# Two modulation sums of the first attention as rows, an earlier weight split in the recurrent mixer, and a last norm without GpSimd

## The chip, the cores and the metric

The kernel runs on one core of one Trainium2 chip. The metric is device time in microseconds (us), from the start of the program to its end. The core has a matmul engine (TensorE, PE in the rows; its weight loads are PEld), a vector engine (VectorE, DVE), a scalar engine for activations (ScalarE, ACT), a general engine (GpSimd, POOL) and a queue engine for transfers (SyncE, SP). They run side by side and meet at semaphores.

## What is computed

The reference runs two networks of two layers over 256 tokens of width 1024, all in fp32. The first has a differential attention (its keys include a context of 256 tokens) beside a Fourier mixer, a SwiGLU, a conformer convolution and a second SwiGLU. The second has a gated linear recurrence (RG-LRU), a shared key/value projection, a block attention and a last RMSNorm. Cut to what the change touches:

```python
def rmsnorm(x, g):
    y = x * lax.rsqrt(jnp.mean(x * x, axis=-1, keepdims=True) + EPS)
    return y * g

# first network: six vectors of 1024 from the conditioning vector c
mod_l = jnp.split((silu_c @ ada_w[i] + ada_b[i])[:, None, :], 6, axis=-1)
x = x + mod_l[2] * y_l
x = x + mod_l[5] * swiglu(modulate(rmsnorm(x, ffn_norm_g[i]), mod_l[3], mod_l[4]), ...)

# recurrent mixer of the second network
u, g = jnp.split(h @ w_in, 2, axis=-1)
r = jax.nn.sigmoid(_block_diag(u, w_a) + b_a)
gi = jax.nn.sigmoid(_block_diag(u, w_x) + b_x)
log_a = -RG_C * r * jax.nn.softplus(-lam)
b_in = jnp.sqrt(-jnp.expm1(2.0 * log_a)) * (gi * u)
hs = scan(a, b_in)
y = (hs * jax.nn.silu(g)) @ w_out

# the very end
return _rmsnorm(x, final_norm_g)
```

## The kernel before

**Dense layers.** A weight matrix comes in units of 128x2048, which SP loads into six landing buffers. ACT rounds a unit to its high part `w_hi` (`split_hi`, L735), DVE makes the low part `w_lo` (`split_lo`, L1342), and PE does three products for each tile: high by high, low by high, high by low (L2228, L2229, L2230, in `half`). Activations have the same two parts, `xT_hi` and `xT_lo`. There are three buffers for the parts, so a split waits until the unit three earlier has been used.

**Jobs.** Each of the vectors of modulation (shift, scale, gate) is a job. POOL loads its weights into `a_land` (L564), DVE multiplies them by the conditioning vector and accumulates into `job_sum`, 128 partitions x 1024 (`job_units`, L1356 and L1359), and PE adds up over the partitions. Job 1 is the shift and job 2 the scale of the first SwiGLU. There are two ways to add up:

- `job_reduce` (L2293 to L2301), for jobs 1 and 2 only: eight matmuls, each with a 128x128 piece of `job_sum` stationary and one column of ones moving. The result is already spread over partitions as columns, and DVE adds the bias (`job_cols`, L1373).
- `job_sums` (L2303 to L2312), for the others: four matmuls with 32 columns of ones stationary and 256 columns of `job_sum` moving. The result is a row. ACT copies it (`job_copy`, L751), PE turns it with two transposes (`job_turn`, L2333 to L2338), and DVE adds the bias (`job_cols`, L1376).

`job_product` (L2326) is a third way, in which PE multiplies the weights itself; job 3 uses it.

**First attention.** The order is written out by hand on each engine. PE does `scores(0)`, `job_reduce(1)`, a wait for DVE's `job_cols(1)`, `scores(1)`, `turn_heads(3)` (transposes of rotated queries, keys and context keys into banks that ACT empties with copies, L899) and products for late values. Then come rounds n = 0 to 11: PE does `scores(n + 2)` (L2481), transposes of the difference of probabilities (`turn_diff`, L2493) and its product with the values (`diff_v`, L2506). DVE finds row maxima (L1640) and makes the difference (L1729 to L1734), ACT the exponentials (L950). `job_reduce(2)` stands at the end of round 4, the wait for its `job_cols(2)` in round 6 on PE, and `job_cols(2)` itself in round 5 on DVE.

**Output projection.** `out_chunk` follows: half of a unit's products, the Fourier products (L2570), further products, transposes of the last heads (`turn_heads_out`, L2472), the first part of `job_product(3)`, and further products.

**Recurrent mixer.** The input projection has four chunks of two units. Behind the third, ACT copies its rows (`rg_rows(2)`, L1150), does the last two groups of gate activations (`rg_sigmoids(6)` and `(7)`, L1170), splits unit `base + 8`, which is the first of the output projection, loads a table of functions and takes square roots (L1206). DVE forms eight products of gate and input (L2082), then the low part of unit `base + 8`, then the states: a product (L2097) and a scan along the tokens (L2044) for each of eight pieces. The state is multiplied by the gate (L2107) and split into high (ACT) and low (DVE, L2089) for the output projection.

**Last norm.** For each of two tiles of 128 tokens ACT squares and sums (L767), DVE adds the two halves (L1461) and applies 1/1024 and epsilon (L1462), POOL raises to the power -1/2 (`pow_tiles`, L556), and DVE scales (`last_rows`, L2212). The result leaves by DMA.

## Time and profile before

| what | value |
|---|---|
| median of three runs | 931.82 us (931.39 to 933.19) |
| the profiled execution | 932.24 us, of which the span of the profile is 930.6 |
| PE busy | 889.6 us, 96% |
| DVE busy | 715.8 us, 77% |
| ACT busy | 466.6 us, 50% |
| POOL busy | 138.3 us, 15% |
| chain that ended last | PE 71%, DVE 15%, issue 5%, ACT 4%, DMA 3%, POOL 1% |
| DMA | 229.37 MB, mean 246 GB/s |

The difference between the execution's own time and the span, 1.64 us, lies around the program and belongs to no instruction. The chain is the path of work that ended last, followed back from the last instruction; a share of PE in it is time in which PE's own work was what the end waited for. A row of the timeline gives the start of a run of like instructions, its length, the engine and line, and in brackets how long the engine had been idle before it and what released it.

### The profile page before, as it was taken

To read this page: it belongs to the slowest core of one execution; us is meant where nothing else is said; L and a number is where in the kernel's file an instruction comes from. 1 tells how busy PE (TensorE), PEld (TensorE's weight loads), DVE (VectorE), ACT (ScalarE), POOL (GpSimd) and SP (SyncE) were. 2 spreads that over 40 slices of the span, in tenths; PEclk is the share of its full clock that TensorE was granted. 3 is DMA by queue.
4 is the path that set the end of the run, shared out by engine and by line. 5 is a ranking of instruction groups with operands and counts; after the bars stand their busy time and mean duration, and the time that the engine had idled before them with its cause. 6 is when DMAs were issued, how large, how long until landed. Compare 5 with 4: busy or idle time off the path is not lost.

```text
span 930.6 us, 12515 instructions
## 1 busy us (share of the span) xinstructions
PE 889.6 (96%) x4411; PEld 703.1 (76%) x4411; DVE 715.8 (77%) x1060; ACT 466.6 (50%) x778; POOL 138.3 (15%) x204
## 2 busy tenths in 40 slices
PE   3999999999999999999999999999999999999996
PEld 1688766777888888778777888888877877878874
DVE  1598689688767768889788778668799889976674
ACT  2462348665444444473385444444455776545761
POOL 0011130415000120032201311111010200101000
PEclk9999999999999999999999999999999999999998
DMA  9997844278998898657646898898857455795001
GB/s 348 384 380 250 284 158 154 82 275 299 403 343 276 309 335 274 240 187 248 232 153 231 305 334 300 278 337 289 291 203 248 148 191 183 271 357 185 23 24 45
DMA packets 121325, 229.37 MB, mean 246 GB/s; under 512 B 8699, under 2 KB 64734, under 8 KB 121274
## 3 DMA queue, kind: packets, MB, share of 16 engines
q1 hardware_dynamic: 94800, 141.57, 43.3%
q0 software_dynamic: 24304, 86.49, 26.4%
q10 hardware_dynamic: 2170, 0.64, 0.3%
q8 instruction: 30, 0.49, 0.2%
q14 instruction: 21, 0.17, 0.1%
HBM read 227.60 MB, written 1.08 MB: 246 GB/s over the span
## 4 chain that ended last, share of the span: by engine, by line
PE 71%; DVE 15%; issue 5%; ACT 4%; DMA 3%; POOL 1%; SPq 0%; ACTq 0%; DVEq 0%; POOLq 0%
PE bank L2228 20%; PE bank L2230 20%; PE bank L2229 20%; DVE w_lo L1342 3%; PE bank L2904 2%; DMA x<-x_dram 1%; DVE job_sum L1359 1%; DMA w_land<-ev_w_in_dram 1%; DVE w_lo L1473 1%; PE bank L2679 1%; PE bank L2481 1%; PE bank L2506 1%; ACT w_hi L735 1%; DVE x L1424 1%; PE bank L2311 1%
## 5 line engine op out<-in xcount | busy, mean ns | idle before, releaser
L2228 PE MATMUL bank<-w_hi,xT_hi 128*128 128x512 f32 x784 | 314.7, 401 | 6.3 <-DVE xT_lo L1486 2.3
L2230 PE MATMUL bank<-w_hi,xT_lo 128*128 128x512 f32 x784 | 306.3, 391 | 0.0
L2229 PE MATMUL bank<-w_lo,xT_hi 128*128 128x512 f32 x784 | 305.8, 390 | 0.0
L1342 DVE TENSOR_TENSOR w_lo<-w_land,w_hi 128x2048 fp32r<-128x2048 f32 x107 | 245.4, 2297 | 77.8 <-ACT w_hi L735 77.6
L735 ACT ACTIVATE w_hi<-w_land 128x2048 fp32r<-128x2048 f32 x107 | 204.4, 1915 | 106.0 <-PE bank L2230 97.6
L2228 PEld LDWEIGHTS bank<-w_hi,xT_hi 128*128 128x128 f32 x784 | 147.6, 188 | 44.3 <-issue 8.7
L2230 PEld LDWEIGHTS bank<-w_hi,xT_lo 128*128 128x128 f32 x784 | 147.3, 188 | 31.7
L2229 PEld LDWEIGHTS bank<-w_lo,xT_hi 128*128 128x128 f32 x784 | 147.8, 188 | 27.9
L1359 DVE SCALAR_TENSOR_TENSOR job_sum<-a_land,silu_c,job_sum 128x1024 f32<-128x1024 f32 x112 | 144.8, 1293 | 6.7 <-DMA a_land<-ada_w_dram 2.2
L2228 PE MATMUL bank<-w_hi,hT_hi 128*128 128x512 f32 x164 | 64.9, 396 | 0.2 <-DVE w_lo L1342 0.2
L2230 PE MATMUL bank<-w_hi,hT_lo 128*128 128x512 f32 x164 | 63.9, 390 | 0.0
L2229 PE MATMUL bank<-w_lo,hT_hi 128*128 128x512 f32 x164 | 63.8, 389 | 0.0
L564 POOL DMA_DIRECT2D a_land<-ada_w_dram x40 | 29.1, 728 | 227.3 <-DVE job_sum L1359 209.1
L1046 ACT ACTIVATE silu_g<-bank 128x256 f32<-128x256 f32 x38 | 12.5, 381 | 64.1 <-PE bank L2230 64.1
L1050 ACT ACTIVATE hT_hi<-bank 128x512 fp32r<-128x512 f32 x20 | 12.0, 599 | 63.0 <-PE bank L2679 61.7
L564 POOL DMA_DIRECT2D a_land<-mod_w_dram x24 | 17.2, 719 | 145.1 <-DVE job_sum L1359 127.3
L2228 PEld LDWEIGHTS bank<-w_hi,hT_hi 128*128 128x128 f32 x164 | 30.8, 188 | 10.0 <-issue 3.3
L1814 DVE TENSOR_TENSOR hid<-silu_g,bank 128x256 f32<-128x256 f32 x44 | 16.7, 416 | 25.4 <-ACT silu_g L1046 23.3
L767 ACT ACTIVATE sq_half<-x 128x512 f32<-128x512 f32 x24 | 15.1, 630 | 41.3 <-DVE x L1424 34.5
L2230 PEld LDWEIGHTS bank<-w_hi,hT_lo 128*128 128x128 f32 x164 | 30.8, 188 | 6.6
L2229 PEld LDWEIGHTS bank<-w_lo,hT_hi 128*128 128x128 f32 x164 | 30.8, 188 | 6.1
L1473 DVE TENSOR_TENSOR w_lo<-w_land,w_hi 128x1024 fp32r<-128x1024 f32 x28 | 33.9, 1217 | 0.0
(368 smaller groups left out, 1155.6 us busy)
## 6 DMA issues: line engine op xcount, KB each, us to landing
w_land<-ffn_w_dram SPq DMA_DIRECT2D x132, 512.0 KB, 5.8
a_land<-ada_w_dram POOLq DMA_DIRECT2D x40, 1024.0 KB, 6.0
a_land<-mod_w_dram POOLq DMA_DIRECT2D x24, 1024.0 KB, 6.3
w_land<-od_pw_w_dram SPq DMA_DIRECT2D x24, 512.0 KB, 4.6
w_land<-ev_w_in_dram SPq DMA_DIRECT2D x20, 512.0 KB, 10.6
w_land<-ada_w_dram SPq DMA_DIRECT2D x16, 512.0 KB, 9.9
a_land<-kv_mod_w_dram POOLq DMA_DIRECT2D x8, 1024.0 KB, 6.9
w_land<-rg_w_in_dram SPq DMA_DIRECT2D x16, 512.0 KB, 5.6
```

Source lines behind the costliest of these rows:

```text
L564: pool.dma_start(a_land[j % 2][:, :].rearrange("p (k n) -> p k n", k=2), kview(w)[:, 2 * j:2 * j + 2, bass.ds(col, D)]).then_inc(a_landed[ ...
L735: act.activation(w_hi[PLACE[u]][:, :], w_land[n % N_LAND][:, :], ACT.Copy).then_inc(s_hi, 1)
L767: act.activation(sq_half[:, n % 2, :], x[:, t, 512 * c:512 * c + 512], ACT.Square, accum_out=ss[:, 2 * t + c:2 * t + c + 1]).then_inc(sem( ...
L1046: act.activation(silu_g[:, t, :], bank[t][:, 0:256], ACT.Silu).then_inc(sem("silu_g"), 1)
L1342: dve.tensor_tensor(w_lo[PLACE[u]][:, :], w_land[n % N_LAND][:, :], w_hi[PLACE[u]][:, :].bitcast(F32), ALU.subtract).then_inc(s_lo, 1)
L1359: ins = dve.scalar_tensor_tensor(out=job_sum[:, :], in0=w, scalar=silu_c[:, c, n:n + 1], in1=job_sum[:, :], op0=ALU.mult, op1=ALU.add)
L1473: return dve.tensor_tensor(w_lo[PLACE[u]][:, cols], w_land[n % N_LAND][:, cols], w_hi[PLACE[u]][:, cols].bitcast(F32), ALU.subtract)
L1814: dve.tensor_tensor(hid[:, t, :], silu_g[:, t, :], bank[t][:, 256:512], ALU.mult).then_inc(sem("hid"), 1)
L2228: pe.matmul(dst, hi, whi, start=start, stop=False)
L2229: pe.matmul(dst, hi, wlo, start=False, stop=False)
L2230: return pe.matmul(dst, lo, whi, start=False, stop=stop)
L2904: ins = pe.matmul(bank[6 + g % 2][:, 256 * e:256 * e + 256], rg_w[n][:, h, k, P * e:P * e + P], uc[:, 2 * h + k, :], start=k == 0, stop=k ...
```

## The change

**In the first attention**, `job_reduce` is gone; jobs 1 and 2 go by `job_sums`, `job_copy`, `job_turn` and `job_cols`, into the second half of bank 5. Job 1 keeps its place behind `scores(0)`: `job_sums(1)` stands there, `job_turn(1)` behind `scores(1)`, and the wait for `job_cols(1)` moves from `scores(1)` to the second group of transposes in `turn_heads(3)`, which writes bank 5. ACT copies the row ahead of the key copies, into a tile of its own (`job_rows1`). Job 2 leaves the rounds: `job_sums(2)` stands in `out_chunk` ahead of the Fourier products, `job_turn(2)` ahead of `turn_heads_out`, ACT's copy behind the last head, and DVE's `job_cols(2)` behind the last `heads_normed`.

**In the recurrent mixer**, ACT splits unit `base + 8` ahead of the last two groups of gate activations, and DVE makes its low part between the sixth and the seventh of the eight gate products.

**In the last norm**, DVE only adds the two halves; ACT takes the square root with scale 1/1024 and bias epsilon, and DVE the reciprocal, for each tile. POOL has nothing to do there. A square root of one column, whose result is overwritten, is put on ACT ahead of the last copies of the block attention's output.

```diff
 def rows_upto(q):
-    return sum(p not in (1, 2) for p in range(q + 1))
+    return q + 1
...
+        job_rows1 = place("job_rows1", [P, 256], S1 + 5 * KB)
...
+        last_std = small("last_std", [P, NT])
...
-        JOB_COLS = {1: bank[3], 2: COLS}
-        JOB_ROWS = {9: bank[4]}
+        JOB_ROWS = {1: bank[5], 2: bank[5], 9: bank[4]}
...
+        def rows_of(q):
+            return job_rows1 if q == 1 else job_rows
+
+        def turned_rows(q):
+            return bank[5][:, 256:512] if q in (1, 2) else COLS[:, 0:256]
...
             load_row("final_norm_g_2", last_gate, "last_g_in")
-            pow_tiles("n_last")
...
@@ ACT, job_copy @@
-                elif q == 3:
+                elif q == 2:
                     act.wait_ge(sem("gate_out"), gate_stored("out"))
...
-                act.activation(job_rows[:, :], src[:, 256:512], ACT.Copy).then_inc(s_rows, 1)
+                act.activation(rows_of(q)[:, :], src[:, 256:512], ACT.Copy).then_inc(s_rows, 1)
...
+                if c == 4:
+                    job_copy(1)
                 if c >= 1:
                     turns(c - 1)
...
             head_out(len(ITS) - 1)
+            job_copy(2)
             full_hi("sub", o_full, xT_hi, range(4, HEADS), 4)
...
+            def last_deviation(t):
+                act.wait_ge(*seen("ms", "n_last", t + 1))
+                act.activation(last_std[:, t:t + 1], ms[:, t:t + 1], ACT.Sqrt, scale=1.0 / D,
+                               bias=eps_col[:, 0:1]).then_inc(sem("rstd"), 1)
...
-                if stage != "out":
+                if stage == "att_out":
+                    half_squares(after, residual_steps, (0, 1), tiles_first=True)
+                    last_deviation(0)
+                    half_squares(after, residual_steps, (2, 3), tiles_first=True)
+                    last_deviation(1)
+                elif stage != "out":
                     half_squares(after, residual_steps, (0, 1, 2), tiles_first=True)
-                if stage == "att_out":
-                    half_squares(after, residual_steps, (3,), tiles_first=True)
...
             rg_rows(2)
+            split_hi(base + 8)
             rg_sigmoids(6)
             rg_sigmoids(7)
-            split_hi(base + 8)
...
             split_hi(base + 10)
+            act.wait_ge(sem("filled"), 5)
+            act.activation(last_std[:, 0:1], eps_col[:, 0:1], ACT.Sqrt)
             act.wait_ge(s_used, base + 8)
             for m in range(2, 6):
                 out_hi(m)
@@ DVE, job_cols @@
-                dve.wait_ge(*((s_sums, q + 1) if q < 3 else (s_red, at(turned_upto(q), i, 1))))
+                dve.wait_ge(s_red, at(cols_upto(q), i, 1))
...
-                if q < 3:
-                    dve.tensor_tensor(dst, JOB_COLS[q][:, 0:KT], bias, ALU.add).then_inc(s_cols, 1)
-                    return
-                turned = COLS[:, 0:256].rearrange("p (b g r) -> p g b r", b=2, g=4)[:, :, :, 0]
+                turned = turned_rows(q).rearrange("p (b g r) -> p g b r", b=2, g=4)[:, :, :, 0]
...
+                elif stage == "n_last":
+                    dve.tensor_tensor(mean_sq, ss[:, 2 * t:2 * t + 1], ss[:, 2 * t + 1:2 * t + 2], ALU.add).then_inc(sem("ms"), 1)
...
+            def last_reciprocal(t):
+                dve.wait_ge(*seen("rstd", "n_last", t + 1))
+                link(dve.reciprocal(rstd[:, t:t + 1], last_std[:, t:t + 1]))
...
-                if n == 5:
-                    job_cols(2)
...
             heads_normed(2, 4, HEADS)
+            job_cols(2)
...
             for k in range(KT):
+                if k == 6:
+                    split_lo(base + 8)
                 dve.wait_ge(sem("rg_sig"), rg_sigs(1, k))
...
-            split_lo(base + 8)
...
             tile_mean("n_last", 1, 4)
-            dve.wait_ge(*seen("rstd", "n_last", 2))
+            last_reciprocal(1)
             last_rows(1, slice(0, D // 2))
@@ PE @@
-            def job_reduce(q):
...
-                    ins = pe.transpose(COLS[:, P * b:P * b + P], job_rows[:, P * b:P * b + P], ident[:, :])
+                    ins = pe.transpose(turned_rows(q)[:, P * b:P * b + P], rows_of(q)[:, P * b:P * b + P], ident[:, :])
...
+                        if n == 9:
+                            pe.wait_ge(s_cols, cols_upto(1))
...
             scores(0)
-            job_reduce(1)
-            pe.wait_ge(s_cols, cols_upto(1))
+            job_sums(1)
+            pe.wait_ge(sem("in_act"), 6)
             scores(1)
+            job_turn(1)
             turn_heads(3)
...
-                if n == 6:
-                    pe.wait_ge(s_cols, cols_upto(2))
...
-                if n == 4:
-                    pe.wait_ge(sem("in_act"), 10)
-                    job_reduce(2)
...
                 half(u, 0, xT_hi, xT_lo, banks, None, "sub", (0,))
+                job_sums(2)
                 pe.wait_ge(sem("d_o"), len(ITS) - 1)
...
                 half(u, 0, xT_hi, xT_lo, banks, None, None, (1,), (0, 1))
+                job_turn(2)
                 turn_heads_out(range(4, HEADS))
                 job_product(3, 0)
```

How the instructions of an engine stand, at three places. Line numbers of the changed kernel are its own: L2322 is `job_sums`, L2348 `job_turn`, L2494 the scores, L2440 the transposes of `turn_heads`, L2580 the Fourier products and L2249 to L2251 the three products.

PE from `scores(0)` on, before:

```order
L2481 MATMUL bank<-kT,qT 128x512 [waits v_lat,rot]
L2481 MATMUL bank<-kT,qT 128x512
L2300 MATMUL bank<-ones,job_sum 128x1 [waits in_act,job_rows,job_step]
L2300 MATMUL bank<-ones,job_sum 128x1 x7
L2481 MATMUL bank<-kT,qT 128x512 [waits job_cols]
L2481 MATMUL bank<-kT,qT 128x512
L2427 MATMUL bank<-ident,rot 128x128 [waits turn_out,rot]
L2427 MATMUL bank<-ident,rot 128x128
L2427 MATMUL bank<-ident,rot 128x128 [waits turn_out,rot]
L2427 MATMUL bank<-ident,rot 128x128
L2427 MATMUL bank<-ident,k_ctx 128x128 [waits turn_out,in_act]
```

and in the changed kernel:

```order
L2494 MATMUL bank<-kT,qT 128x512 [waits v_lat,rot]
L2494 MATMUL bank<-kT,qT 128x512
L2322 MATMUL bank<-job_sum,ones 32x256 [waits job_rows,job_cols,job_step]
L2322 MATMUL bank<-job_sum,ones 32x256 x3
L2494 MATMUL bank<-kT,qT 128x512 [waits in_act]
L2494 MATMUL bank<-kT,qT 128x512
L2348 MATMUL bank<-ident,job_rows_86 128x128 [waits job_rows]
L2348 MATMUL bank<-ident,job_rows_86 128x128
L2440 MATMUL bank<-ident,rot 128x128 [waits turn_out,rot]
L2440 MATMUL bank<-ident,rot 128x128
L2440 MATMUL bank<-ident,rot 128x128 [waits job_cols,turn_out,rot]
L2440 MATMUL bank<-ident,rot 128x128
```

The wait for `job_cols` has moved from the second scores (L2481) to the second group of transposes (L2440), and the eight one-column products have become four products and two transposes.

PE at the Fourier products of the output projection, before:

```order
L2230 MATMUL bank<-w_hi_56,xT_lo 128x512
L2570 MATMUL bank<-ftT,four_g 128x256 [waits d_o]
L2570 MATMUL bank<-ftT,four_g 128x256 x3
L2228 MATMUL bank<-w_hi_56,xT_hi 128x512
L2229 MATMUL bank<-w_lo_59,xT_hi 128x512
L2230 MATMUL bank<-w_hi_56,xT_lo 128x512
L2228 MATMUL bank<-w_hi_56,xT_hi 128x512
L2229 MATMUL bank<-w_lo_59,xT_hi 128x512
L2230 MATMUL bank<-w_hi_56,xT_lo 128x512
L2472 MATMUL bank<-ident,o_tok 128x128 [waits xn]
L2472 MATMUL bank<-ident,o_tok 128x128 x3
```

and in the changed kernel:

```order
L2251 MATMUL bank<-w_hi_56,xT_lo 128x512
L2322 MATMUL bank<-job_sum,ones 32x256 [waits job_rows,job_cols,job_step]
L2322 MATMUL bank<-job_sum,ones 32x256 x3
L2580 MATMUL bank<-ftT,four_g 128x256 [waits d_o]
L2580 MATMUL bank<-ftT,four_g 128x256 x3
L2249 MATMUL bank<-w_hi_56,xT_hi 128x512
L2250 MATMUL bank<-w_lo_59,xT_hi 128x512
L2251 MATMUL bank<-w_hi_56,xT_lo 128x512
L2249 MATMUL bank<-w_hi_56,xT_hi 128x512
L2250 MATMUL bank<-w_lo_59,xT_hi 128x512
L2251 MATMUL bank<-w_hi_56,xT_lo 128x512
L2348 MATMUL bank<-ident,job_rows 128x128 [waits job_rows]
```

The four products of `job_sums(2)` stand ahead of the Fourier products, and the two transposes of `job_turn(2)` stand ahead of those of the heads.

DVE in the recurrent mixer, at the gate products, the low part `w_lo_60` of unit `base + 8` and the states, before:

```order
L2073 SCALAR_TENSOR_TENSOR x<-x,rstd,gate 128x1024
L2078 SCALAR_TENSOR_TENSOR b_seq<-y_full,b_seq 128x256 [waits rg_a2] x8
L2082 SCALAR_TENSOR_TENSOR i_gate<-i_gate,uc 128x256 [waits rg_sig] x8
L1342 TENSOR_TENSOR w_lo_60<-w_land_49,w_hi_57 128x2048 [waits w_hi]
L2097 TENSOR_TENSOR i_gate<-i_gate,b_seq 128x256 [waits rg_iu,rg_sqrt] x2
L2044 SCALAR_TENSOR_TENSOR uc<-r_gate,i_gate 128x256 [waits rg_b]
```

and in the changed kernel (L2104 are the gate products, L1359 the low part, L2118 and L2064 the states):

```order
L2093 SCALAR_TENSOR_TENSOR x<-x,rstd,gate 128x1024
L2098 SCALAR_TENSOR_TENSOR b_seq<-y_full,b_seq 128x256 [waits rg_a2] x8
L2104 SCALAR_TENSOR_TENSOR i_gate<-i_gate,uc 128x256 [waits rg_sig] x6
L1359 TENSOR_TENSOR w_lo_60<-w_land_49,w_hi_57 128x2048 [waits w_hi]
L2104 SCALAR_TENSOR_TENSOR i_gate<-i_gate,uc 128x256 [waits rg_sig] x2
L2118 TENSOR_TENSOR i_gate<-i_gate,b_seq 128x256 [waits rg_iu,rg_sqrt] x2
L2064 SCALAR_TENSOR_TENSOR uc<-r_gate,i_gate 128x256 [waits rg_b]
```

The low part has moved ahead of the last two gate products.

## Rows read from the trace of the kernel before

**Rows 1.** Windows; per stretch: length, busy us of each engine, granted clock, DMA.
```profile
core 0: us, PE busy (x) PEld busy (x) DVE busy (x) ACT busy (x) POOL busy (x), PEclk, DMA share, GB/s
116.00:120.00 4.00, 3.69 (x13) 1.68 (x13) 3.28 (x8) 0.80 (x3) 0.00 (x0) 0.57 0.54 216
120.00:925.00 805.00, 787.59 (x3910) 627.37 (x3908) 637.97 (x935) 421.88 (x712) 127.75 (x182) 1.00 0.68 236
172.00:178.00 6.00, 6.00 (x29) 4.99 (x28) 2.40 (x7) 1.69 (x7) 1.57 (x2) 1.00 0.22 83
```

**Rows 2.** Timeline, first attention: start, us, engine, line, operation, [idle before <-releaser].
```profile
112.91 1.13 PE L2481 MATMUL bank<-kT,qT 64*128 64x512 f32 x4
...
113.97 1.95 PE L2300 MATMUL bank<-ones,job_sum 128*128 128x1 f32 x16
...
115.95 0.17 DVE L1373 TENSOR_TENSOR mcol<-bank,pcol 128x8 f32<-128x8 f32 x1 [4.29 <-PE bank L2300]
...
116.18 1.97 PE L2481 MATMUL bank<-kT,qT 64*128 64x512 f32 x4 [0.26 <-DVE mcol L1373]
...
118.80 0.81 ACT L899 ACTIVATE kT<-bank 128x256 f32<-128x256 f32 x2 [8.21 <-PE bank L2427]
...
119.93 0.48 PE L2228 MATMUL bank<-w_hi,ctxT_hi 128*128 128x512 f32 x1
```

**Rows 3.** Timeline, PE: job sums of job 0, transposes of a later job.
```profile
90.69 0.64 PE L2311 MATMUL bank<-job_sum,ones 128*32 128x256 f32 x8
...
249.07 0.38 PE L2337 MATMUL bank<-ident,job_rows 128*128 128x128 f32 x2
```

**Rows 4.** Groups by line and form: DVE's reciprocals of one column.
```profile
L2185 DVE RECIPROCAL rsum<-esum 128x1 f32<-128x1 f32 x16 | 2.6, 161 | 0.2 <-ACT ap__186 L1270 0.2
```

**Rows 5.** Timeline, rounds of the first attention.
```profile
149.12 1.84 PE L2300 MATMUL bank<-ones,job_sum 128*128 128x1 f32 x16
...
152.12 1.29 DVE L1640 TENSOR_REDUCE mx<-bank 128x1 f32<-128x512 f32 x2 [0.34 <-PE bank L2481]
```

**Rows 6.** Timeline, output projection of the first attention.
```profile
178.01 0.60 PE L2472 MATMUL bank<-ident,o_tok 128*128 128x128 f32 x4
...
179.18 0.81 ACT L774 ACTIVATE xT_hi<-o_full 128x256 fp32r<-128x256 f32 x2 [5.35 <-DVE o_full L1407]
```

**Rows 7.** Timeline, recurrent mixer.
```profile
742.04 1.09 ACT L1150 ACTIVATE rg_tok<-bank 128x512 f32<-128x512 f32 x2 [1.23 <-PE bank L2230]
...
745.50 0.84 ACT L1170 ACTIVATE i_gate<-bank,half_bias 128x256 f32<-128x256 f32 x2 [0.89 <-PE bank L2904]
...
746.00 0.79 DVE L2082 SCALAR_TENSOR_TENSOR i_gate<-i_gate,uc 128x256 f32<-128x256 f32 x2 [0.94 <-ACT i_gate L1170]
...
746.23 1.92 ACT L735 ACTIVATE w_hi<-w_land 128x2048 fp32r<-128x2048 f32 x1
...
748.16 1.28 ACT L1206 ACT_TABLE_LOAD   x1
...
748.17 2.29 DVE L1342 TENSOR_TENSOR w_lo<-w_land,w_hi 128x2048 fp32r<-128x2048 f32 x1 [1.38 <-ACT w_hi L735]
...
749.45 2.57 ACT L1206 ACTIVATE b_seq<-b_seq 128x256 f32<-128x256 f32 x8
...
750.38 0.75 DVE L2097 TENSOR_TENSOR i_gate<-i_gate,b_seq 128x256 f32<-128x256 f32 x2
...
764.62 0.47 PE L2228 MATMUL bank<-w_hi,xT_hi 128*128 128x512 f32 x1 [1.01 <-DVE xT_lo L2089]
```

**Rows 8.** Timeline: a square root of one column (conv stage), then the program's end.
```profile
458.58 0.20 ACT L1120 ACTIVATE rln<-eps_col 128x1 f32<-128x1 f32 x1
...
902.85 1.21 ACT L1292 ACTIVATE xT_hi<-bank 128x256 fp32r<-128x256 f32 x4 [1.44 <-PE bank L3038]
...
905.00 0.39 PE L2228 MATMUL bank<-w_hi,xT_hi 128*128 128x512 f32 x1
...
923.72 0.16 DVE L1461 TENSOR_TENSOR ms<-ss 128x1 f32<-128x1 f32 x1 [0.79 <-ACT sq_half L767]
...
924.73 1.41 DVE L2212 SCALAR_TENSOR_TENSOR xn<-x,rstd,last_gate 128x512 f32<-128x512 f32 x2 [0.66 <-POOL rstd L556]
```

More of the change, by code:

```diff
@@ L86, in rows_upto @@
 def rows_upto(q):
-    return sum(p not in (1, 2) for p in range(q + 1))
+    return q + 1
 def cols_upto(q):
     return sum(p not in ROW_ONLY for p in range(q + 1))
-def turned_upto(q):
-    return sum(p not in ROW_ONLY and p > 2 for p in range(q + 1))
 STAGES = [("in", 10), ("out", 4), ("ffn0", 3 * FCH), ("pw1", 8), ("pw2", 4), ("ffn1", 3 * FCH),
@@ L1795, in dense_residual @@
                     dve.wait_ge(sem("last_g_in"), 16)
-                    dve.wait_ge(*seen("rstd", after, 1))
+                    last_reciprocal(0)
                     return left
@@ L2291, in gate_mid @@
                 return mid
-            def job_reduce(q):
-                pe.wait_ge(s_step, 8 * q + 8)
-                pe.wait_ge(*((s_rows, 1) if q == 1 else (s_cols, cols_upto(q - 1))))
-                if q == 1:
-                    pe.wait_ge(sem("in_act"), 6)
-                for k in range(KT):
-                    ins = pe.matmul(JOB_COLS[q][:, k:k + 1], job_sum[:, k * P:k * P + P], ones[:, 0:1], start=True, stop=True)
-                ins.then_inc(s_sums, 1)
             def job_sums(q, i=None):
```

## The prediction

> **What bounds the kernel now.** I read the windows first: in the 805 us between 120 and 925 us the matmul engine PE is busy for 787.59 us, at a granted clock of 1.00 (the higher of its two levels, 2.4 GHz) [rows 1]. What the reader is to see there is that nothing but PE can set the pace over any length of time. So the end moves only by what PE executes, by what PE waits for, and by the tail behind PE. The one stretch in the middle of the program with a lower clock is 116 to 120 us, with a mean of 0.57 [rows 1]: that is half rate (1.2 GHz) for 4 x 0.43 / 0.5 = 3.4 us. The change touches this very place. Then I read the timeline at each place that the diff names, for the wait that ends last there.
>
> **Part A, job 1 between scores(0) and scores(1).** Before, from the start of the one-column products at 113.97 to the first projection product at 119.93, PE spends 5.96 us: 1.95 on the 16 one-column records, 0.26 waiting for VectorE (DVE) to add the bias, 1.97 on scores(1), and the remaining 1.8 on the transposes of turn_heads(3) [rows 2]. scores(0), the same work at full clock, occupies PE for 113.97 - 112.91 = 1.06 [rows 2], so scores(1) pays 0.9 for the clock.
> After, four products with a constant 32-column operand take the place of eight one-column ones. The same form for job 0 took 0.64 [rows 3]; I count 0.6, as its end overlaps the next matmul. scores(1) no longer waits for DVE and counts 1.06. The two added transposes took 0.38 including the pipeline's tail [rows 3]; I count 0.25. turn_heads(3) at full clock: its eight records of the same shape elsewhere take about 1.2 (twice the 0.60 of [rows 6]), but its third and fourth pair wait for ScalarE (ACT) to empty a bank, two copies of 0.40 each [rows 2]: about 0.3 + 0.1 + 0.8 + 0.35 = 1.55. Its second pair now waits for the bias addition (0.17 on DVE) behind the transposes; the first pair (0.3) covers most of it, so I add 0.05. Together 0.6 + 1.06 + 0.25 + 1.55 + 0.05 = 3.5 instead of 5.96: **-2.4**.
> Covers: ACT's added copy of the row (0.40, as one of the two copies of the same form at 118.80) falls in 8.21 us in which ACT stood idle [rows 2] and under scores(1). If ACT were late, job_turn would wait, up to 0.4. DVE's bias addition stays ahead of the row maxima and starts at about the time it does now, 115.95 [rows 2], since the row it needs is turned at 113.97 + 0.6 + 1.06 + 0.25 = 115.9.
> Bounds: if the clock falls here after all, scores(1) and the transposes keep the half rate, and the gain is 1.95 + 0.26 - 0.6 - 0.25 - 0.05 - 0.2 (ACT copy partly uncovered) = 1.1. If turn_heads(3) takes the bare 1.2, it is 2.75.
>
> **Part B, job 2 taken out of the rounds.** Before, its 16 records hold PE for 1.84, and the scores after them come late: DVE idles 0.34 before the row maxima, and did the bias addition (0.17 as for job 1) just ahead of that [rows 5]. PE's 1.84 is mostly cover, since DVE sets the pace of a round; I count 0.44 of the 0.5 as gained. The same work now stands in the output projection, where PE is busy for 6.00 of the 6 us from 172 to 178 [rows 1]; there it is paid in full: 0.6 + 0.25 = 0.85. ACT's row copy falls into a gap of 5.35 in which ACT waited for DVE, and DVE, which waited for PE's transposes, does its addition ahead of them [rows 6]. job_product(3), behind it on PE, now waits for DVE's bias addition; the four transposes in between (0.60 [rows 6]) cover 0.17 and two semaphore hops. Net **+0.4**. Bounds: +0.35 if all 0.5 is gained in the rounds, +1.0 if nothing is and the records cost their whole durations (0.64 + 0.38).
>
> **Part C, the split of unit rg_in+8.** PE stands idle for 1.01 at 764.62, waiting for DVE's low part of the gated state [rows 7]. That chain runs back over DVE without a break to 748.17, where DVE has waited 1.38 for ACT's high part of a weight unit, which ACT began at 746.23 behind the last sigmoids [rows 7]. After, ACT begins it behind rg_tok, at 742.04 + 1.09 = 743.13, and ends at 745.05; the two sigmoid groups (0.84 each) follow to 746.73. DVE does its first six i_gate products to about 746.3, the low part (2.29) to 748.6, the last two (0.79) to 749.4, and starts the states at 749.4 instead of 750.38 [rows 7]. ACT's square roots begin at 746.73 + 1.28 for the table load = 748.0 instead of 749.45, so they do not take the place of the wait. PE's last gate products wait for sigmoid groups that stay ahead of the moved split. **-1.0**, capped by PE's own 1.01. From below it is 0, if the state was PE's or ACT's to give.
>
> **Part D, the last norm.** On the second tile the path from DVE's mean square at 923.72 to the last scaling at 924.73 [rows 8] is: addition 0.16, a second DVE operation, POOL's power, two hops. From the end of the addition that is 0.85. After: a hop, ACT's square root on 128x1 (0.20, as the same form at 458.58), a hop, DVE's reciprocal (0.16) [rows 4, 8]. With 0.05 a hop and 0.03 behind the reciprocal: 0.49. **-0.35**, bounds -0.2 and -0.45. POOL is out of it.
> The square root needs another table. The change has it loaded by a dummy square root ahead of the copies at 902.85. ACT stands idle there for 1.44 [rows 8]; the load (1.28 [rows 7]) and a dummy of 0.20 end 0.05 late. PE needs that product only at 905.00 [rows 8], and the first of the four copies (1.21 / 4 = 0.3) with DVE's subtraction behind it (0.4, as its other operations on 128x256 [rows 7]) and two hops is done 0.8 after 902.85: 1.3 of slack, so I cost it at nothing. The table load at 748.16 follows the operation before it at once, and the square roots start as it ends [rows 7]: a switch costs 1.28 and no more.
> The Trainium skill ("ScalarE: Activation LUTs", What ACT_TABLE_LOAD costs) says otherwise and against this change: 1283 ns for the load plus a drain of about 1380 ns at every switch. By that the dummy would end 1.4 later, the first low part would come about 0.1 late for PE, and the sum would be 0.1 higher; the load at 748.16 agrees with the 1283 ns and shows no drain.
>
> **Sum.** -2.4 + 0.4 - 1.0 - 0.35 = -3.35. Behind A, B and C the kernel is bound by PE, so each shift goes through to the end. The profiled execution took 932.24; the median of the runs is 931.82, 0.42 below. The sum gives 928.9 from the one and 928.5 from the other: I say **928.7**.
>
> **The rivals.** First, *the clock falls here after all*, or the fall is a chance of the profiled run. Rows against a link with the work: the second burst of 16 one-column products, at 149.12, was followed by no fall [rows 5, 1]. Then A gives 1.1, the sum is -2.05, and the time 930.0 between the two bases. 0.12.
> Second, *C moves the wait only*: the last words of the chain may be PE's (transposes of the gate) or ACT's (its Silu). Then C is 0, the sum -2.35, 929.7. Against it stands DVE's unbroken chain. 0.09.
> Third, on the other side, *the clock falls at the work that B lengthens*: job sums, the Fourier products, transposes and one-column products follow each other there on PE, which sets the pace. Half rate costs 0.5 per us. To pass +1.86 (0.2%) from -3.35 it takes 10.4 us at half rate there, three falls of the 3.4 us seen [rows 1]; with the fall at A kept as well it takes 7.8. With 9 us and A at 1.1: -2.05 + 4.5 = +2.45, 934.5. For it: these are short products like those before the fall of now. Against it: the same stretch holds 1.00 today. 0.05.
> Fourth, *a new wait eats A*: scores(1) hides neither ACT's copy nor the bias, so that A is near -1.5 and B near +1.0. Sum -1.85, 930.2. 0.06.
>
> **How the numbers follow.** Forecast 0.68, the rivals 0.12, 0.09, 0.05 and 0.06. A measurement of this kernel can tell about 0.2%, 1.86 us, from no change: below 929.96 is faster. The forecast and the second rival are faster (0.77), and so is somewhat under half of the first, which lies on the bound (0.05); less 0.02 for the forecast's tail that gives 0.80. The rest of the first, the fourth and that tail are the same (0.15), and the third is slower (0.05). Range: below, all parts at their good ends, -2.75 + 0.35 - 1.0 - 0.45 = -3.85, and the median as base: 928.0, less 0.4 for the scatter of the runs (the lowest is 0.43 under the median): 927.6. Above, the first and the fourth rival with some scatter: 930.8.
>
> **What would show it.** In the profile after: clock 1.00 from 113 to 121 and PE's first late projection 3.5 us after the job sums (A; at half clock, the first rival). The row maxima of the seventh round without the wait of 0.34, and the stretch from the first output product to the one-column products of job 3 longer by 0.85 (B). No idle of PE of 1.01 before the first rg_out product with a late half (C; an idle left there, the second rival). ACT's square root and a reciprocal of DVE between the last mean and the last scaling, within 0.5 (D), and PE without a gap at 905. I am wrong if the time is above 930.8, above all if the clock row is 1.00 everywhere and the time still does not fall.

## The result

| | before | changed |
|---|---|---|
| median | 932.33 us (931.39 to 933.63, 6 runs) | 927.06 us (926.29 to 928.64, 6 runs) |
| profiled execution | 932.24 us, span 930.6 | 926.29 us, span 924.6 |

The ratio is 0.9943, with a 95% interval of 0.9933 to 0.9953: the change takes 5.3 us off, 0.57%. Forecast were 3.35 us and 928.7, with a range of 927.6 to 930.8. The time lies below that range. The profiled execution of the changed kernel is the fastest of its six, 0.8 under the median, so the two traces lie 6.0 us apart where the medians lie 5.3 apart.

### The profile after

The page's first and fourth part in the changed kernel:

```profile
PE 886.5 (96%) x4399; PEld 699.8 (76%) x4399; DVE 715.3 (77%) x1060; ACT 469.7 (51%) x784; POOL 137.5 (15%) x202
...
PE 70%; DVE 17%; issue 4%; ACT 4%; DMA 3%; SPq 0%; POOL 0%; ACTq 0%; DVEq 0%; POOLq 0%
```

PE is busy for 3.1 us less of a span that is 6.0 us shorter. About half of the gain is therefore not in PE's work at all.

To find where the rest went, I compared the starts of the same instruction in the two traces, at points where one part of the change is over and the next not begun:

| instruction, place | before | changed | shift |
|---|---|---|---|
| PE, `scores(0)` | 112.91 | 112.93 | +0.02 |
| PE, first late projection | 119.93 | 117.54 | -2.39 |
| PE, difference transposes of round 2 | 137.13 | 134.41 | -2.72 |
| DVE, first heads for the output projection | 170.11 | 167.14 | -2.97 |
| DVE, first residual behind the projection | 186.85 | 184.87 | -1.98 |
| DVE, low part of a unit before the recurrence | 726.76 | 724.61 | -2.15 |
| DVE, low part of a unit in the second network | 828.54 | 824.87 | -3.67 |
| DVE, last scaling of the second tile | 924.73 | 920.79 | -3.94 |
| end of the span | 930.6 | 924.6 | -6.0 |

Read downwards, A gave 2.41 up to the late projection; 0.33 came up to round 2; B gave 0.25 in the rounds and cost 0.99 in the projection; 0.17 came by drift in the middle, where nothing is changed; C gave 1.52; D's path gave 0.29 (and 0.02 between). Behind the last scaling, where the sum had no term, another 2.0 went.

The 0.33 is not A's. It lies in two of DVE's accumulations of `job_sum`, of which the second started late before the change. In the kernel before, in the changed kernel, and in a kernel with A as before (`d_only`, see the experiments):

```profile
131.55 2.96 DVE L1359 SCALAR_TENSOR_TENSOR job_sum<-a_land,silu_c,job_sum 128x1024 f32<-128x1024 f32 x2
...
129.19 2.60 DVE L1376 SCALAR_TENSOR_TENSOR job_sum<-a_land,silu_c,job_sum 128x1024 f32<-128x1024 f32 x2
...
132.95 2.60 DVE L1370 SCALAR_TENSOR_TENSOR job_sum<-a_land,silu_c,job_sum 128x1024 f32<-128x1024 f32 x2
```

Before, GpSimd adds a bias row, for which it had waited for a transfer, from 132.12 to 133.43, in the middle of the two. In `pool_memset`, whose first attention is the changed one, such an addition stands there too (131.69 to 132.43), and the two take 3.14. So this piece goes with the moment of a transfer; that the addition holds DVE is read from these times, no run tests it.

**Part A.** Timeline of the first attention in the changed kernel, and its windows (granted clock third from the end of a row):

```profile
113.99 0.64 PE L2322 MATMUL bank<-job_sum,ones 128*32 128x256 f32 x8
...
114.56 1.13 PE L2494 MATMUL bank<-kT,qT 64*128 64x512 f32 x4
...
114.69 0.39 ACT L754 ACTIVATE job_rows<-bank 128x256 f32<-128x256 f32 x1 [4.08 <-PE bank L2322]
...
115.62 0.44 PE L2348 MATMUL bank<-ident,job_rows 128*128 128x128 f32 x2
...
115.89 0.92 PE L2440 MATMUL bank<-ident,rot 128*128 128x128 f32 x4
...
116.09 0.17 DVE L1390 TENSOR_TENSOR mcol<-bank,pcol 128x8 f32<-128x8 f32 x1 [4.41 <-PE bank L2348]
...
117.54 0.48 PE L2249 MATMUL bank<-w_hi,ctxT_hi 128*128 128x512 f32 x1
```

```profile
116.00:120.00 4.00, 3.71 (x20) 2.66 (x19) 3.80 (x9) 1.54 (x4) 0.00 (x0) 1.00 0.54 213
120.00:920.00 800.00, 784.24 (x3893) 624.13 (x3891) 636.32 (x931) 423.42 (x714) 126.98 (x180) 1.00 0.68 237
```

From the first product of the sums to the late projection are 3.55 us, against the 5.96 of [rows 2]; 3.5 were forecast. The row copy is over at 115.08, ahead of the transposes. The clock stays at 1.00, where [rows 1] had 0.57.

**Part B.** PE in the changed kernel at the round without the burst, and in the output projection:

```profile
149.05 0.65 PE L2506 MATMUL bank<-ident,diff 128*128 128x128 f32 x4 [1.40 <-DVE diff L1755]
...
172.02 0.64 PE L2322 MATMUL bank<-job_sum,ones 128*32 128x256 f32 x8
172.59 1.99 PE L2580 MATMUL bank<-ftT,four_g 128*128 128x256 f32 x8
...
175.82 0.38 PE L2348 MATMUL bank<-ident,job_rows 128*128 128x128 f32 x2
```

Where the burst of [rows 5] had stood, PE now idles for 1.40 waiting for DVE. The 1.84 that left PE had been almost all cover.

**Part C.** ACT, DVE and PE of the changed kernel, the places of [rows 7]:

```profile
740.85 1.91 ACT L738 ACTIVATE w_hi<-w_land 128x2048 fp32r<-128x2048 f32 x1
...
743.87 2.29 DVE L1359 TENSOR_TENSOR w_lo<-w_land,w_hi 128x2048 fp32r<-128x2048 f32 x1
...
746.74 0.76 DVE L2118 TENSOR_TENSOR i_gate<-i_gate,b_seq 128x256 f32<-128x256 f32 x2
...
761.27 0.39 PE L2249 MATMUL bank<-w_hi,xT_hi 128*128 128x512 f32 x1
```

The low part no longer waits for ACT, and the product at 761.27 (764.62 before) no longer waits for DVE.

**Part D.** The last norm's second tile in the changed kernel, and the dummy square root with its table:

```profile
920.07 0.16 DVE L1475 TENSOR_TENSOR ms<-ss 128x1 f32<-128x1 f32 x1 [0.79 <-ACT sq_half L770]
920.27 0.29 ACT L1017 ACTIVATE last_std<-ms,eps_col 128x1 f32<-128x1 f32 x1 [0.23 <-DVE ms L1475]
920.59 0.16 DVE L1483 RECIPROCAL rstd<-last_std 128x1 f32<-128x1 f32 x1 [0.36 <-ACT last_std L1017]
920.79 1.42 DVE L2233 SCALAR_TENSOR_TENSOR xn<-x,rstd,last_gate 128x512 f32<-128x512 f32 x2
```

```profile
897.77 1.28 ACT L1337 ACT_TABLE_LOAD   x1
...
899.07 0.20 ACT L1337 ACTIVATE last_std<-eps_col 128x1 f32<-128x1 f32 x1
899.20 1.21 ACT L1307 ACTIVATE xT_hi<-bank 128x256 fp32r<-128x256 f32 x4
```

From the end of the addition to the scaling are 0.56 instead of 0.85; the square root with its scale and bias took 0.29, not 0.20. The table load cost nothing: the copies at 899.20 stand 3.65 earlier than at 902.85, as everything around them does, and no drain shows behind the load.

**The closing.** The page counts drains and semaphore instructions as no work, so they stand neither in the busy time nor in the timeline. They are in the view of one source line: here the line at which the program ends, with an engine's queue, instruction, count, duration in ns (least, median, greatest) and start in us. Before:

```profile
L215 POOLq EVENT_SEMAPHORE  x2: 17/17/17, 930.4 to 930.5; - x2
...
L215 POOLq DRAIN  x1: 6232/6232/6232, 924.1 to 924.1; - x1
...
L215 SPq COMPARE_BRANCH  x1: 38/38/38, 928.2 to 928.2; - x1
L215 SPq DRAIN  x1: 7/7/7, 928.3 to 928.3; - x1
```

and in the changed kernel:

```profile
L210 POOLq EVENT_SEMAPHORE  x2: 17/17/17, 924.4 to 924.5; - x2
L210 POOLq DRAIN  x1: 6697/6697/6697, 891.6 to 891.6; - x1
...
L210 SPq COMPARE_BRANCH  x1: 38/38/38, 924.2 to 924.2; - x1
L210 SPq DRAIN  x1: 7/7/7, 924.4 to 924.4; - x1
```

SyncE waits there until the output has landed (its branch), and POOL's semaphore instruction then opens the closing barrier. Before, SyncE is ready at 928.3, and POOL's drain, begun at its last power, runs until 924.1 + 6.2 = 930.3. Only then comes the barrier, at 930.4: 2.0 us in which nothing else is pending. In the changed kernel POOL's drain is over at 898.3, and the barrier follows SyncE at once.

### The profile page after: what moved, and what is told of

Read it like the earlier page. It is cut to its first block, busy times and chain, and to the rows that moved or that the text cites. A ratio compares the mean times of both kernels' runs of the same rounds, so it can differ in the third digit from the quotient of the medians.

```text
span 924.6 us, 12495 instructions
## 1 busy us (share of the span) xinstructions
PE 886.5 (96%) x4399; PEld 699.8 (76%) x4399; DVE 715.3 (77%) x1060; ACT 469.7 (51%) x784; POOL 137.5 (15%) x202
## 3 DMA queue, kind: packets, MB, share of 16 engines
HBM read 227.60 MB, written 1.08 MB: 247 GB/s over the span
## 4 chain that ended last, share of the span: by engine, by line
PE 70%; DVE 17%; issue 4%; ACT 4%; DMA 3%; SPq 0%; POOL 0%; ACTq 0%; DVEq 0%; POOLq 0%
PE bank L2249 20%; PE bank L2251 20%; PE bank L2250 20%; DVE w_lo L1359 3%; DVE job_sum L1376 1%; DMA x<-x_dram 1%; DVE w_lo L1494 1%; DMA w_land<-ev_w_in_dram 1%; PE bank L2915 1%; DVE mx L1661 1%; PE bank L2690 1%; PE bank L2322 1%; ACT w_hi L738 1%; DVE x L1438 1%; ACT xfull L1147 1%
## 5 line engine op out<-in xcount | busy, mean ns | idle before, releaser
L2249 PE MATMUL bank<-w_hi,xT_hi 128*128 128x512 f32 x784 | 314.7, 401 | 5.2 <-DVE xT_lo L1507 2.2
L2251 PE MATMUL bank<-w_hi,xT_lo 128*128 128x512 f32 x784 | 306.3, 391 | 0.0
L1359 DVE TENSOR_TENSOR w_lo<-w_land,w_hi 128x2048 fp32r<-128x2048 f32 x107 | 245.4, 2296 | 76.7 <-ACT w_hi L738 76.5
L2249 PEld LDWEIGHTS bank<-w_hi,xT_hi 128*128 128x128 f32 x784 | 147.5, 188 | 42.7 <-issue 7.2
L2251 PEld LDWEIGHTS bank<-w_hi,xT_lo 128*128 128x128 f32 x784 | 147.3, 188 | 31.9
L2249 PE MATMUL bank<-w_hi,hT_hi 128*128 128x512 f32 x164 | 64.9, 396 | 0.1
L2251 PE MATMUL bank<-w_hi,hT_lo 128*128 128x512 f32 x164 | 64.0, 390 | 0.0
L2249 PEld LDWEIGHTS bank<-w_hi,hT_hi 128*128 128x128 f32 x164 | 30.8, 188 | 9.9 <-issue 3.3
L2251 PEld LDWEIGHTS bank<-w_hi,hT_lo 128*128 128x128 f32 x164 | 30.8, 188 | 6.6
```

The source lines that it names most:

```text
L1359: dve.tensor_tensor(w_lo[PLACE[u]][:, :], w_land[n % N_LAND][:, :], w_hi[PLACE[u]][:, :].bitcast(F32), ALU.subtract).then_inc(s_lo, 1)
L2249: pe.matmul(dst, hi, whi, start=start, stop=False)
L2251: return pe.matmul(dst, lo, whi, start=False, stop=stop)
```

## The experiments

Two theories about the unforeseen 2 us were to be told apart: that the closing drain of GpSimd holds the barrier, and that the 2 us lie in the output's transfer or in the clock. Then each other part was undone by itself. All medians are beside the kernel before on the same chip: 932.53 us (20 runs) for `pool_late`, `pool_early`, `d_undone` and `d_only`, 932.15 (21) for `a_undone`, `b_undone`, `c_undone` and `sums_round`, 931.98 (11) for the other four. "Above" the changed kernel is counted from its 927.06; counted over the kernel before of each batch, such a difference moves by up to 0.4.

**A GpSimd power that nobody reads, at the end** (`pool_late`):

```diff
             load_row("final_norm_g_2", last_gate, "last_g_in")
+            pool.wait_ge(*seen("ms", "n_last", 2))
+            pool.tensor_tensor(pool_junk[:, 0:1], ms[:, 1:2], neg_half[:, 1:2], ALU.pow)
```

> The changed kernel with one GpSimd power added, of one column, that waits for the second tile's mean square and whose result nobody reads. The norm's own path is untouched. Theory (GpSimd's closing drain): the drain stands behind this power, ends about 5.6 us after it, some 2.0 us behind the landing of the output, and holds the closing barrier: 929.1, with 2.0 us between SyncE's drain and GpSimd's barrier instruction. Rival (the 2 us lie in the transfer of the output, or in the clock of the profiled run): 927.1.

Measured: 929.23 us (928.3 to 929.98). The closing line of this kernel:

```profile
L210 POOLq EVENT_SEMAPHORE  x2: 17/17/17, 927.2 to 927.3; - x2
...
L210 POOLq DRAIN  x1: 6232/6232/6232, 920.9 to 920.9; - x1
...
L210 SPq DRAIN  x1: 7/7/7, 925.1 to 925.1; - x1
```

SyncE is ready at 925.1 and the barrier opens at 927.2. One power of one column, on nobody's path, costs the 2.1 us.

**The same power, 5.4 us earlier** (`pool_early`: it waits for the first tile's mean square instead).

> The same added GpSimd power, but waiting for the first tile's mean square, some 5.4 us earlier. Theory (drain): its drain ends near 921.5, before the output has landed at 924.2, and nothing waits for it: 927.1. If any late work on GpSimd cost time at the end, whenever it stands, it would be 929.1 as with the later power.

Measured: 926.96 us (926.36 to 927.9).

```profile
L210 POOLq DRAIN  x1: 6610/6610/6610, 915.5 to 915.5; - x1
...
L210 SPq DRAIN  x1: 7/7/7, 925.1 to 925.1; - x1
```

The drain is over at 922.1, 3 us before SyncE is ready, and costs nothing. It is not late work on GpSimd as such that costs, but a drain that outlasts the output.

**A memset in its place** (`pool_memset`: `pool.memset(pool_junk[:, 0:1], 0.0)` behind the second tile's mean square).

> The changed kernel with a GpSimd memset of one column, in place of the power of the earlier experiment, behind the second tile's mean square. Theory (the closing drain is GpSimd's own, whatever it did last): the drain again ends some 5.6 us behind the memset, 1.5 to 2.0 behind the output, about 929. Rival (it is the power that is slow to leave): the drain is over before the output lands, 927.1.

Measured, one run: 929.8 us. About 1.0 of it belongs to a low clock near 43 us (below): PE is 0.23 behind the changed kernel at 42 and 1.18 at 62.

```profile
L210 POOLq EVENT_SEMAPHORE  x2: 17/17/17, 927.9 to 928.0; - x2
...
L210 POOLq DRAIN  x1: 5747/5747/5747, 922.2 to 922.2; - x1
...
L210 SPq DRAIN  x1: 7/7/7, 926.3 to 926.3; - x1
```

The memset takes 0.10, its drain ends at 927.9, and the barrier stands 1.6 behind SyncE. So it isn't the power that is slow to leave. In all five kernels whose last GpSimd work is a power or a memset (this one, the two before it, `d_undone` and the kernel before), the drain ends 5.63 to 5.65 us behind the end of that work.

**The last norm as before, in the changed kernel** (`d_undone`: D's lines of the change taken back).

> The changed kernel with its last norm as before (GpSimd power, DVE scale and epsilon). Theory (drain): 0.3 for the norm's path and 2.0 for the closing drain, 929.4. Rival (path alone): 927.4.

Measured: 929.69 us (929.29 to 930.83), 2.6 above the changed kernel. POOL's drain starts at 921.8 and takes 6.2; SyncE is ready at 926.1. The theory's 929.4 was met within 0.3.

**The new last norm alone, in the kernel before** (`d_only`).

> The kernel before with the last norm of the changed kernel alone. Theory (drain): 2.3 below the kernel before, 930.0, and the closing gap of 2.0 between SyncE's drain and GpSimd's barrier instruction gone. Rival (path alone): 0.3 below, 932.0.

Measured: 930.99 us (929.1 to 932.37), ratio 0.9981 (0.9972 to 0.9989). That is 1.5 below the kernel before and not 2.3. The closing gap is gone: SyncE's drain and POOL's barrier instruction both stand at 929.3. But in this profile PE is 1.40 late already at 112, before anything is changed, and 1.22 late at 917, behind a low clock near 43 us that the profile of before doesn't have. Its window:

```profile
42.00:50.00 8.00, 8.00 (x37) 6.64 (x37) 6.89 (x17) 5.38 (x10) 2.20 (x3) 0.79 1.06 406
```

Its span is 1.08 shorter all the same, so the trace gives D 1.08 + 1.22 = 2.30. Why the medians give less is left open; more executions with that low clock would do it, but only one of each kernel is profiled. The interval, 1.0 to 2.6 us, still holds the 2.3.

**One-column products back for job 1** (`a_undone`):

```diff
             scores(0)
-            job_sums(1)
-            pe.wait_ge(sem("in_act"), 6)
+            job_reduce(1)
+            pe.wait_ge(s_cols, cols_upto(1))
             scores(1)
-            job_turn(1)
             turn_heads(3)
```

> The changed kernel with job 1 summed by eight one-column products again, and the second scores waiting for its bias addition. Theory (the one-column products cost their 1.95 and the wait, and the clock falls behind them): a low clock of 3.4 us again near 116 us, and the late projection 2.4 to 2.7 later: 929.6. Rival (the fall was a chance of one execution): clock 1.00 there, only 1.1 to 1.4 later: 928.3.

Measured: 929.99 us (928.81 to 930.75), 2.9 above. Windows around the place, in this kernel:

```profile
116.00:122.00 6.00, 5.61 (x26) 3.92 (x27) 4.84 (x9) 1.53 (x4) 0.00 (x0) 0.72 0.54 214
```

The low clock is back: a mean of 0.72 over 6 us is half rate for 3.4. Between 112 and 120.3 PE falls behind the changed kernel by 2.38, and by another 0.45 until 137. The 0.45 is again DVE's: a small operation ahead of the accumulations takes 0.64 there instead of 0.17, beside GpSimd's addition (132.41 to 133.13).

**The burst without the wait behind it** (`a_nowait`: as above, but the columns go to bank 5 and `job_cols(1)` is only waited for in `turn_heads(3)`, as in the changed kernel).

> The changed kernel with job 1 summed by eight one-column products into bank 5, but the second scores not waiting for the bias addition, which only the second transposes of turn_heads(3) need. Theory (the burst of one-column products itself lets the clock fall): a low clock of 3.4 us near 116 to 119 again, and the late projection some 2.4 later than in the changed kernel: 929.5. Rival (the wait of 0.26 behind the burst lets it fall): clock 1.00 there, and only 1.95 - 0.57 - 0.27 = 1.1 later: 928.2.

Measured: 929.12 us (927.26 to 929.96). The place in this kernel, and its window:

```profile
114.29 1.95 PE L2326 MATMUL bank<-ones,job_sum 128*128 128x1 f32 x16
116.16 1.13 PE L2509 MATMUL bank<-kT,qT 64*128 64x512 f32 x4
...
119.54 0.63 PE L2256 MATMUL bank<-w_lo,ctxT_hi 128*128 128x512 f32 x1
```

```profile
116.00:122.00 6.00, 5.76 (x24) 4.07 (x24) 5.52 (x10) 1.48 (x4) 0.48 (x1) 0.72 0.42 165
```

There is no idle behind the burst, and the clock falls all the same, a little later: now at the projection, whose products take 0.63 instead of 0.39. PE is 2.1 late at 120.3 (2.4 were expected). The rival, that the wait lets the clock fall, is out.

**One-column products back for job 2, in round 4** (`b_undone`: B's lines taken back).

> The changed kernel with job 2 summed by eight one-column products in round 4 again. Theory (the move costs 0.96 in the output projection and gives 0.22 in the rounds, as the two profiles read): 0.7 faster, 926.3. Rival (the prediction's +0.4 net): 926.65. If the burst lets the clock fall as job 1's did: up to 1.5 slower than the first, 927.8, with a low clock near 147 us.

Measured: 926.21 us (925.58 to 927.24). By the trace, PE loses 0.49 in the rounds (0.16 to 0.65 behind, 0.40 at 171) and is 0.68 ahead at 190: moving job 2 costs 0.84 net up to there. Farther on the traces don't compare so finely: from 190 to 500 us a second execution of the changed kernel (`after_again`, below) falls 1.0 behind the first with nothing changed, and the lead of `b_undone` is 0.85 at 300 and 0.16 at 500. By the runs alone it can't be told from the changed kernel (ratio 0.9945, 0.9925 to 0.9964). The same burst lets no clock fall here:

```profile
146.00:150.00 4.00, 4.00 (x33) 3.23 (x32) 3.55 (x9) 3.22 (x10) 0.00 (x0) 1.00 0.67 203
150.00:154.00 4.00, 3.72 (x27) 2.65 (x27) 3.82 (x11) 3.33 (x10) 0.00 (x0) 1.00 0.37 129
```

**The split of unit base + 8 back behind the gates** (`c_undone`: C's lines taken back).

> The changed kernel with unit base + 8 split behind the last gate activations, and its low part behind all gate products. Theory (PE loses from start to start, 1.17, and the slower restart of 0.26 behind the idle): 1.4 slower, 928.5, the idle of 1.0 back before the low half of the first output products. Rival (the idle as the row gives it, 1.01): 928.05.

Measured: 928.26 us (927.9 to 929.55), 1.2 above the changed kernel; by the trace PE goes from 1.66 behind (1.4 of it already at 36 us) to 3.15 behind at this place, 1.49. PE at the place:

```profile
762.71 0.39 PE L2250 MATMUL bank<-w_hi,xT_lo 128*128 128x512 f32 x1
764.11 0.47 PE L2248 MATMUL bank<-w_hi,xT_hi 128*128 128x512 f32 x1 [1.01 <-DVE xT_lo L2109]
764.42 0.39 PE L2249 MATMUL bank<-w_lo,xT_hi 128*128 128x512 f32 x1
764.64 0.39 PE L2250 MATMUL bank<-w_hi,xT_lo 128*128 128x512 f32 x1
```

Products follow each other every 0.23 us, though each shows 0.39, because they overlap. From 762.71 to 764.11 are 1.40: PE loses 1.17, not the 1.01 of the bracket, which counts from the modelled end of a product. The first start behind the idle takes 0.31, and some 0.2 more is lost up to 770.

**Job 2's sums in PE's idle time of round 5** (`sums_round`):

```diff
-        JOB_ROWS = {1: bank[5], 2: bank[5], 9: bank[4]}
+        JOB_ROWS = {1: bank[5], 9: bank[4]}
...
+                if n == 5:
+                    pe.wait_ge(sem("in_act"), 10)
+                    job_sums(2)
                 turn_diff(n)
...
                 half(u, 0, xT_hi, xT_lo, banks, None, "sub", (0,))
-                job_sums(2)
```

> The changed kernel with the four products of job 2's sums moved from the output projection into round 5, where PE stood idle for 1.40, into columns 256 to 511 of bank 7; the row copy and the transposes stay where they are. Theory (PE's idle hides them, the output projection gets 0.6 shorter): 926.45. Rival (PE's order in the round delays the difference transposes): 927.0.

Measured: 926.96 us (926.05 to 927.15). The median doesn't show the 0.6; the profiled execution had the low clock near 43 us, though in its trace PE gains 0.78 on the changed kernel between 171 and 178. So it was timed again beside the changed kernel (`after_again`, `sums_round2`).

> The changed kernel once more, beside the next one on the same chip: 927.1, with GpSimd's drain over long before the end and no low clock near 116 us. A low clock near 43 us, if it comes, is not the change's: up to 1.5 more.

Measured: 927.26 us (927.1 to 928.22).

> The changed kernel with job 2's sums in round 5, as before, timed beside the changed kernel. Theory (hidden in PE's idle): 0.6 to 0.8 under the changed kernel of the same batch. Rival (no gain, as the medians of the two batches read): the same within 0.2.

Measured: 926.79 us (925.93 to 926.81); ratios to before 0.9941 (0.9929 to 0.9954) and, for the changed kernel of the same batch, 0.9952 (0.9939 to 0.9965). PE in the round:

```profile
147.19 0.64 PE L2322 MATMUL bank<-job_sum,ones 128*32 128x256 f32 x8
...
148.65 0.65 PE L2506 MATMUL bank<-ident,diff 128*128 128x128 f32 x4 [0.82 <-DVE diff L1755]
```

The sums are hidden; DVE still comes last, and the idle shrinks from 1.40 to 0.82. Up to the projection PE stands as in the changed kernel of the batch (0.29 ahead at 171 as at 112), and at 190 it is 1.05 ahead: 0.76 gained. The runs put it 0.5 below the changed kernel, with intervals that overlap. It is no better than `b_undone`, which gains 0.84 at the same place and had 926.21 in the batch in which `sums_round` had 926.96, again with overlapping intervals.

## Why the prediction was wrong

**Part D failed.** The text said "-0.35, bounds -0.2 and -0.45. POOL is out of it." The path was right (0.29). What went out with POOL was not only its power but the drain behind it. Before the change it ended 2.0 us after SyncE was ready. The sum put this at nothing. D is worth 2.3: 2.30 by the trace of the norm alone, 2.6 by the medians of the changed kernel without it, 1.5 (1.0 to 2.6) by those of the norm alone. The late power shows the 2.0 without the norm, and the early one that the drain costs nothing when it ends before the output. I followed the critical path to the last instruction that counts as work and took the rest of the span as constant. The rows of that rest were there to be read in the profile of before.

**Part A** was forecast at -2.4, bounds -1.1 and -2.75. Its stretch took 3.55 us where 3.5 were worked out, and term by term (sums, scores, turn, transposes of the heads with their wait) 0.57, 1.06, 0.27 and 1.65 where 0.6, 1.06, 0.25 and 1.60 stood: this is not luck. Up to the late projection A is worth 2.41 by the two traces, and undoing it costs 2.38. The first rival, that the clock falls here after all or by chance, is out for the profiled executions: with the burst of one-column products at this place the clock fell in all four kernels that have it (before, and those named d_only, a_undone and a_nowait, the first low clock stretch between 116 and 119 us), without it in none of the other ten. Other executions may go without the fall: of 52 runs of the kernel before beside the experiments, 15 had a mean clock of 0.994 and took 930.36 to 931.70 us, where the profiled one had 0.992 and 932.24. None of the 15 is profiled, so this stays open.

**Part B** was forecast at +0.4 and is +0.74 by the two traces up to 185 us (0.75 by undoing it; 0.83 and 0.84 up to 190). Every second round came 0.48 earlier, near the 0.44 that was counted, but the others only 0.20, and 0.25 was left behind the rounds. The projection took 0.99 rather than 0.85. Both terms were mis-sized in the bad direction; the bound of +1.0 holds. The third rival, a low clock there, didn't come: in windows of 8 us the changed kernel has 1.00 in every one from 32 to 920 us (the mean over 800 us would not show a short fall).

**Part C** was forecast at -1.0 and "capped by PE's own 1.01". It is 1.5. The cap was read from an idle time that counts from a modelled end; from start to start PE lost 1.17, and the slow restart came on top. DVE's chain had 1.47 to give (750.38 against 746.74, less the 2.17 that PE was ahead already), so the wait disappeared. The second rival is out.

**The table load** hid as forecast: the dummy square root stands 0.02 behind the 1.28 of its load, and at ten of the eleven loads of the changed kernel the next operation starts within 0.05. The Trainium skill ("ScalarE: Activation LUTs", What ACT_TABLE_LOAD costs) gives 1283 ns for the load and a drain of about 1380 ns at every switch. The load agrees; the drain shows nowhere here.

A, B and C together are -3.2 by the traces where -3.0 were forecast: A was right, and that the errors of B (+0.34) and C (-0.5) nearly cancel is luck. The 2.0 of the closing drain alone put the time out of the range.

## What to carry to other kernels

Follow the chain to the end of the span, not to the last work: if the barrier opens later than SyncE's wait for the output is over, look for the engine whose closing drain outlasts it, and take that engine's last work out or move it earlier. On GpSimd here the last work had to end some 5.6 us before the output had landed. Here a burst of one-column matmuls in a stream that PE bounds was dear twice, in itself (16 records took 1.95 us) and in the clock behind it, but where PE waits for DVE anyway, as in the rounds, the same burst was nearly free. Take idle time of PE from start to start of its products, not from the bracket.

## What the runs showed of the hardware

- GpSimd's drain at the program's end takes 5.6 us beyond its last compute instruction, a power and a memset alike, and 5.9 to 6.4 beyond its last DMA issue in the nine profiles where that comes last (892.15 to 898.29 in the changed kernel). ACT's and DVE's drains in the changed kernel take 0.32 and 1.45, and end with their work.
- The same 16 one-column records were followed by a low clock between the first scores (four kernels of four), and by none in the rounds (the kernel before, `d_only`, `b_undone`). What tells the places apart the runs don't show.
- In six of the fourteen profiled executions the granted clock was half for 3.4 us near 43 us, where no kernel differs from another, and PE was 1.5 to 1.6 later at 58 us for it; 1.0 of that was left from 62 us on. In `c_undone`, without this fall, PE was 1.4 late at 36 us. Such things are one reason why runs of one kernel differ by 2 us, and why differences of half a microsecond were read from traces here, at places close to the change.
- Where an addition of GpSimd's stood in the middle of two accumulations of DVE's near 132 us, the two took 2.96 us (the kernel before) and 3.14 (`pool_memset`), and 2.60 where it didn't (`d_only`).
